# Norm transposes by DMA in a fused encoder layer, with the output norm factors moved into the output weights

**Trace summary.** How to read it: one execution, slowest core, us unless ns; L and a number is a source line. 1 busy time by engine, 2 the same in 40 slices (tenths; PEclk the granted TensorE clock), 3 DMA queues, 4 the chain that set the end, 5 groups by cost and what they waited for, 6 DMA issues and landing times.

```text
span 841.3 us, 15771 instructions; the slowest of 8 cores (833.8 to 841.3 us)
## 1 busy us (share of the span) xinstructions
PE 771.6 (92%) x4822; PEld 439.8 (52%) x4822; DVE 575.3 (68%) x1007; ACT 517.1 (61%) x995; POOL 241.2 (29%) x303
## 2 busy tenths in 40 slices
PE   1979899898977987999999999999999999999995
PEld 0334444444444544666666444467777677644442
DVE  3579999999997786888888211178888888821111
ACT  3189898898887898677777211176776766721111
POOL 3200203004031233455554200034444444410000
PEclk9979999999998999999999999999999999999998
DMA  7992253433564767878775663334344343204333
GB/s 184 173 216 66 76 138 90 119 82 102 111 128 103 149 107 121 188 126 138 134 132 101 139 124 51 50 51 71 56 77 68 60 77 65 38 16 67 51 51 50
DMA packets 31747, 83.00 MB, mean 99 GB/s; under 512 B 11952, under 2 KB 12720, under 8 KB 30768
## 3 DMA queue, kind: packets, MB, share of 16 engines
q0 software_dynamic: 15216, 56.14, 41.0%
q1 hardware_dynamic: 16448, 25.85, 9.9%
HBM read 99.67 MB, written 20.62 MB: 143 GB/s over the span
## 4 chain that ended last, share of the span: by engine, by line
PE 70%; DVE 9%; issue 8%; DMA 6%; ACT 5%; POOL 1%; DVEq 0%; ACTq 0%; SPq 0%; POOLq 0%
PE ps L1002 36%; PE ps L1036 21%; PE ps L662 5%; PE ps L742 3%; DMA sb_xio<-x 3%; PE ps L1006 3%; DMA sb_r<-w_in 2%; DMA h<-sb_hn2T 2%; DVE sb_arena L1731 1%; DVE sb_arena L1560 1%; DVE sb_arena L1633 1%; PE ps L673 1%; DVE sb_xio L1739 1%; DVE sb_sm L1583 1%; DVE sb_hn2T L1578 1%
## 5 line engine op out<-in xcount | busy, mean ns | idle before, releaser
L1002 PE MATMUL ps<-sb_hn2T,sb_xio 128*128 128x343 bf16 (+1 forms) x2304 | 350.8, 311 | 5.2 <-DVE sb_arena L2025 3.1
L2025 DVE SCALAR_TENSOR_TENSOR sb_arena<-ps,sb_cst,sb_arena 128x341 f32<-128x341 f32 (+2 forms) x576 | 303.5, 591 | 53.5 <-ACT sb_arena L1486 53.4
L1002 PEld LDWEIGHTS ps<-sb_hn2T,sb_xio 128*128 128x128 bf16 x2304 | 222.5, 98 | 117.5 <-issue 6.8
L1486 ACT ACTIVATE sb_arena<-ps,sb_cst 128x341 f32<-128x341 f32 (+2 forms) x288 | 186.4, 654 | 76.8 <-PE ps L1002 51.2
L512 POOL TENSOR_TENSOR sb_arena<-sb_arena 128x342 bf16<-128x342 f32 x144 | 131.2, 915 | 203.5 <-ACT sb_arena L1460 173.1
L1036 PE MATMUL ps<-sb_r,sb_arena 128*128 128x512 bf16 x816 | 176.4, 379 | 0.0
L1036 PEld LDWEIGHTS ps<-sb_r,sb_arena 128*128 128x128 bf16 x816 | 79.8, 98 | 95.9
L2051 DVE SCALAR_TENSOR_TENSOR sb_bc<-ps,sb_smf,sb_bc 128x1024 f32<-128x1024 f32 x17 | 21.8, 1284 | 155.4 <-ACT sb_smf L1513 155.4
L1508 ACT ACTIVATE sb_xio<-ps 128x1024 bf16<-128x1024 f32 x17 | 17.4, 1024 | 142.8 <-PE ps L1036 142.8
L662 PE MATMUL ps<-sb_arena,sb_r 128*128 128x512 bf16 (+1 forms) x480 | 99.3, 363 | 2.6 <-DVE sb_arena L1571 1.5
L1460 ACT ACTIVATE sb_arena<-sb_arena 128x342 f32<-128x342 f32 x144 | 70.9, 496 | 2.5 <-DVE sb_arena L2025 2.4
(11 more groups left out here) (120 smaller groups left out, 638.7 us busy)
## 6 DMA issues: line engine op xcount, KB each, us to landing
sb_xio<-w_up POOLq DMA_DIRECT2D x48, 512.0 KB, 5.8
sb_xio<-x SPq DMA_DIRECT2D x17, 512.0 KB, 7.6
sb_xio<-x POOLq DMA_DIRECT2D x17, 512.0 KB, 6.1
y<-sb_xio SPq DMA_DIRECT2D x17, 512.0 KB, 3.7
y<-sb_bc POOLq DMA_DIRECT2D x17, 512.0 KB, 5.4
sb_r<-w_down POOLq DMA_DIRECT2D x12, 512.0 KB, 7.5
sb_r<-w_in POOLq DMA_DIRECT2D x4, 1024.0 KB, 19.3
h<-sb_hn2T SPq DMA_DIRECT2D x9, 256.0 KB, 3.3
```

The source lines that it names most:

```text
L1002: m = pe.matmul(bk[:, 0:n + 2], lhsT=wup[j % 3][:, kt, hb * 128:(hb + 1) * 128], rhs=hn2T[:, kt, t0:t0 + n + 2], start=(kt == 0), stop=(kt ...
L1486: act.activation(out=acc[:, 0:nq], in_=B[BANK[u] + i][:, 0:nq], func=AF.Identity, scale=C("wcf", 1, cc * 3), bias=C("bcf", 1, cc)).then_in ...
L2025: dve.scalar_tensor_tensor(out=acc[:, 0:nq], in0=bk[:, tap:tap + nq], scalar=C("wcf", 1, cc * 3 + tap), in1=acc[:, 0:nq], op0=ALU.mult, op ...
```

**Timings so far.**

| what | value |
|---|---|
| time, median of 3 runs | 842.08 us (841.73 to 842.36) |
| profiled execution, time | 842.36 us |
| its span on the slowest core | 841.3 us (cores: 833.8 to 841.3) |
| TensorE matmul busy | 771.6 us, 92% |
| VectorE busy | 575.3 us, 68% |
| ScalarE busy | 517.1 us, 61% |
| GpSimd busy | 241.2 us, 29% |
| DMA moved | 83.00 MB, mean 99 GB/s |

**Reference program.**

```python
hn = rmsnorm(x, g_pre1)
z = hn @ w_in                       # gate | xa | u | v, 512 columns each
xa_c, new_conv = causal_dwconv(xa, conv_prev, w_conv_a, b_conv_a)
h, h_last = rg_lru(xa_c, h0, w_r, b_r, w_i, b_i, lam, reset_first)
ya = rmsnorm(h * jax.nn.gelu(gate_a), g_out_a)
vn = layernorm(v, g_v, b_v)
yb = rmsnorm(spatial_gate(u, vn, w_s, b_s), g_out_b)
mix = jnp.concatenate([ya, yb], axis=-1) @ w_o
x = x + rmsnorm(mix, g_post1)
hn2 = rmsnorm(x, g_pre2)
up = hn2 @ w_up
upc, new_ffn = causal_dwconv(up, ffn_prev, w_conv_f, b_conv_f)
f = (jax.nn.gelu(upc[..., :D_FF]) * upc[..., D_FF:]) @ w_down
x = x + rmsnorm(f, g_post2)
```

**Modification.**

- The norm transposes of tiles 4 to 16 of the first norm, and of all tiles of the second, are DMA transposes issued by SyncE, from xnb into hnT, hn2T or the staging tile. Those of tiles 0 to 3 of the first norm stay on TensorE with VectorE's copy.
- hn2T's data start at column 16, not 2, with the two halo columns just ahead.
- ScalarE's square for the second norm writes its unused elements into the xnb tile that the norm will fill, not into hn2T or the staging tile.
- w_o is loaded as float32 by SyncE in four parts (into the room of hn2T), and GpSimd multiplies it by the gains g_out_a and g_out_b into bf16. VectorE's write of yT is then a product of two tensors, two tiles in one instruction.
- The identity is loaded as float32 by SyncE and cast by VectorE.
- The orders of calls of all engines, NORM_SEQ and RING_SEQ are rearranged.

```diff
-HCOLS = 2 + NPH + NSS
+HOF = 16
+HCOLS = HOF + NPH + NSS
...
+    wof = [hn2T[:, :, :].rearrange("p a b -> p (a b)")[:, 4096 * i:4096 * i + 4096].bitcast(F32).rearrange("p (a b) -> p a b", a=2)
+           for i in range(2)]
...
+    def norm_done(n):
+
+        w, t = KIND[n]
+        if w == 1 and t < 4:
+            return p_tr, t + 1
+        if w == 1:
+            return m_hn1[n % 2], hn1_landed(t, n % 2)
+        return m_hn2[n % 2], hn2_landed(t, n % 2)
...
+    def sp_norm1(t):
+
+        k, s = block_of(t)
+        n = NORM[(1, t)]
+        sp.wait_ge(v_xn, n + 1)
+        if k > 1:
+            sp.wait_ge(p_g, 4 * (k - 1))
+            sp.wait_ge(p_u, 4 * (k - 1))
+            sp.wait_ge(p_xa, 4 * (k - 1))
+            sp.wait_ge(p_v, tiles_of(k - 2)[-1] + 1)
+        sp.dma_start_transpose(out=hnT[k % 2][:, :, s * 128:(s + 1) * 128], in_=xnb[n % 2][:, :]).then_inc(m_hn1[n % 2], 16)
+
+    def sp_norm2(t):
+
+        n = NORM[(2, t)]
+        sp.wait_ge(v_xn, n + 1)
+        if t > 8:
+            sp.wait_ge(m_h2, 16 * (t - 8))
+        dst = hn2T[:, :, hcol(t):hcol(t) + 128] if t in TILES[0] else stg[:, :, :]
+        sp.dma_start_transpose(out=dst, in_=xnb[n % 2][:, :]).then_inc(m_hn2[n % 2], 16)
+
     def sp_h2(t):
-        sp.wait_ge(v_hn2, t + 1)
-        sp.dma_start(out=h2_d[:, :, hcol(t) - 2:hcol(t) + 126], in_=stg[:, :, :]).then_inc(m_h2, 16)
+        par = NORM[(2, t)] % 2
+        sp.wait_ge(m_hn2[par], hn2_landed(t, par))
+        sp.dma_start(out=h2_d[:, :, hcol(t) - HOF:hcol(t) - HOF + 128], in_=stg[:, :, :]).then_inc(m_h2, 16)
...
-    def pool_wo(k2):
-        pool.dma_start(out=wo_sb[:, 4 * k2:4 * k2 + 4, :], in_=wo_d[:, 4 * k2:4 * k2 + 4, :]).then_inc(m_wo[k2], 16)
+    def pool_wg(i):
+
+        pool.wait_ge(m_cst, 16)
+        pool.wait_ge(m_wo[i % 2], 16 * (i // 2 + 1))
+        for z in range(2):
+            kt = 2 * i + z
+            gain = C("goa", 1, kt) if kt < 4 else C("gob", 1, kt - 4)
+            pool.tensor_scalar(out=wo_sb[:, kt, :], in0=wof[i % 2][:, z, :], scalar1=gain, scalar2=None, op0=ALU.mult).then_inc(l_wg, 1)
...
     def pool_a():
-        pool_ident()
         pool_win(1)
         pool_ws()
         pool_win(0)
         pool_wri()
-        pool_win(2)
-        pool_win(3)
-        pool_wo(1)
         pool_tp(0, 0)
         pool_tp(0, 1)
         pool_tp(0, 2)
-        pool_wo(0)
         pool_tp(0, 3)
+        pool_win(2)
+        pool_win(3)
+        pool_wg(0)
+        pool_wg(1)
...
     def act_pre2(k, s):
         t = tiles_of(k)[s]
         act.wait_ge(m_ac[t % NXO], 16 * (t // NXO + 1))
-        if t > 8:
-            act.wait_ge(m_h2, 16 * (t - 8))
-        junk = hn2T[:, :, hcol(t):hcol(t) + 128] if t in TILES[0] else stg[:, :, :]
-        act.activation(out=junk, in_=xo[t % NXO].rearrange("p (a b) -> p a b", a=8), func=AF.Square,
+        n = NORM[(2, t)]
+        if n >= 2:
+            act.wait_ge(*norm_done(n - 2))
+        act.activation(out=xnb[n % 2][:, :], in_=xo[t % NXO], func=AF.Square,
                        accum_out=SM(k, "ssq2", s)).then_inc(a_s2, 1)
...
     def dve_xn(which, t):
...
         if n >= 2:
-            dve.wait_ge(p_tr, n - 1)
+            dve.wait_ge(*norm_done(n - 2))
...
-        src, gain = ((ya, "goa"), (yb, "gob"))[g]
+        src = (ya, yb)[g]
         dve.wait_ge(a_rg, 2 * k + 2 - g)
-        for j in (2 * h, 2 * h + 1):
-            dve.scalar_tensor_tensor(out=yT[:, 4 * g + j, 0:N], in0=src[:, j, 0:N], scalar=C(gain, 1, j),
-                                     in1=rg[:, g, 0:N], op0=ALU.mult, op1=ALU.mult).then_inc(v_ys, 1)
+        dve.tensor_tensor(out=yT[:, 4 * g + 2 * h:4 * g + 2 * h + 2, 0:N], in0=src[:, 2 * h:2 * h + 2, 0:N],
+                          in1=rg[:, g, 0:N].unsqueeze(1).to_broadcast([128, 2, N]), op=ALU.mult).then_inc(v_ys, 2)
```

More of the change, by code:

```diff
@@ L227, in _build @@
     m_wdn = [S("m_wdn%d" % k) for k in range(12)]
+    l_wg = S("l_wg")
+    v_hz = S("v_hz")
+    v_idb = S("v_idb")
     v_zero, a_lam, v_set, p_cs, v_cs = [S(n) for n in ("v_zero", "a_lam", "v_set", "p_cs", "v_cs")]
-    a_s1, a_l1, a_r1, a_s2, a_l2, a_r2, v_xn, p_tr, v_hn1, v_hn2 = [S(n) for n in (
-        "a_s1", "a_l1", "a_r1", "a_s2", "a_l2", "a_r2", "v_xn", "p_tr", "v_hn1", "v_hn2")]
+    a_s1, a_l1, a_r1, a_s2, a_l2, a_r2, v_xn, p_tr, v_hn1 = [S(n) for n in (
+        "a_s1", "a_l1", "a_r1", "a_s2", "a_l2", "a_r2", "v_xn", "p_tr", "v_hn1")]
+    m_hn1 = [S("m_hn1_%d" % par) for par in range(2)]
+    m_hn2 = [S("m_hn2_%d" % par) for par in range(2)]
     p_v, v_bs, v_ag, a_lv, a_rv, v_nm, a_vn, l_vb, l_vs = [S(n) for n in (
@@ L287, in x_landed, with hn1_landed, hn2_landed @@
         return 16 * (1 if t < NXI + NXO else t // NXI)
+    def hn1_landed(t, par):
+        return 16 * sum(1 for was in range(4, t + 1) if NORM[(1, was)] % 2 == par)
+    def hn2_landed(t, par):
+        return 16 * sum(1 for was in range(t + 1) if NORM[(2, was)] % 2 == par)
+    def norm_done(n):
[5 more added lines that the diff above has]
+        return m_hn2[n % 2], hn2_landed(t, n % 2)
     def sp_load(t):
@@ L336, in sp_a @@
         sp_load(7)
+        sp_norm1(4)
+        sp_wo(0)
+        sp_gains()
         sp_load(8)
+        sp_norm1(5)
+        sp_norm1(6)
+        sp_norm1(7)
+        sp_wo(1)
+        sp_wo(2)
+        sp_wo(3)
         sp_load(9)
         sp_load(10)
+        sp_norm1(8)
         sp_load(11)
-        sp_gains()
         sp_load(12)
+        sp_norm1(9)
+        sp_norm1(10)
         sp_load(13)
-        sp_load(14)
+        sp_norm1(11)
+        sp_norm1(12)
         sp_store(0)
         sp_store(1)
+        sp_load(14)
+        sp_load(15)
+        sp_norm1(13)
+        sp_norm2(0)
+        sp_norm2(1)
+        sp_load(16)
         sp_store(2)
         sp_store(3)
-        sp_load(15)
+        sp_norm2(2)
+        sp_norm2(3)
+        sp_norm1(14)
+        sp_norm1(15)
+        sp_norm1(16)
         sp_store(4)
         sp_store(5)
+        sp_norm2(4)
+        sp_norm2(5)
         sp_store(6)
-        sp_load(16)
         sp_store(7)
+        sp_gvb()
+        sp_norm2(6)
+        sp_norm2(7)
         sp_store(8)
         sp_store(9)
+        sp_norm2(8)
         sp_store(10)
         sp_h2(8)
-        sp_gvb()
+        sp_norm2(9)
+        sp_store(11)
         sp_h2(9)
+        sp_norm2(10)
         sp_h2(10)
-        sp_store(11)
         sp_vns()
-        sp_h2(11)
+        sp_norm2(11)
         sp_store(12)
         sp_store(13)
+        sp_h2(11)
+        sp_norm2(12)
         sp_h2(12)
+        sp_norm2(13)
+        sp_store(14)
         sp_h2(13)
+        sp_norm2(14)
         sp_h2(14)
-        sp_h2(15)
-        sp_h2(16)
-        sp_store(14)
         sp_store(15)
         sp_store(16)
+        sp_norm2(15)
+        sp_h2(15)
+        sp_norm2(16)
+        sp_h2(16)
     def sp_program():
@@ L386, in sp_program @@
         sp.wait_ge(m_h2, 16 * 9)
-        sp.dma_start(out=hn2T[:, :, 2:HCOLS], in_=h2_d[:, :, :]).then_inc(m_h2l, 16)
+        sp.dma_start(out=hn2T[:, :, HOF:HCOLS], in_=h2_d[:, :, :]).then_inc(m_h2l, 16)
         sp.wait_ge(v_fs, 48)
@@ L504, in pool_unit @@
             pool.wait_ge(p_wo, 17)
-            pool.wait_ge(p_tr, 34)
+            pool.wait_ge(p_tr, 4)
+            for par in range(2):
+                pool.wait_ge(m_hn1[par], hn1_landed(16, par))
+            for par in range(2):
+                pool.wait_ge(m_hn2[par], hn2_landed(16, par))
             pool.wait_ge(p_ss, 10)
@@ L563, in pool_a @@
         pool_acc(1, 1)
-        pool_acc(1, 2)
-        pool_acc(1, 3)
         pool_tp(3, 0)
         pool_tp(3, 1)
+        pool_acc(1, 2)
         pool_tp(3, 2)
         pool_tp(3, 3)
+        pool_tp(4, 0)
+        pool_acc(1, 3)
+        pool_wup_first(0)
+        pool_wup_first(1)
         pool_acc(2, 0)
         pool_acc(2, 1)
+        pool_vs()
+        pool_tp(4, 1)
         pool_acc(2, 2)
-        pool_tp(4, 0)
-        pool_tp(4, 1)
+        pool_vs2()
         pool_tp(4, 2)
-        pool_wup_first(0)
-        pool_wup_first(1)
-        pool_vs()
         pool_tp(4, 3)
         pool_acc(2, 3)
-        pool_vs2()
+        pool_acc(3, 0)
+        pool_acc(3, 1)
+        pool_acc(3, 2)
+        pool_unit(0, 0, 0)
+        pool_unit(0, 0, 1)
+        pool_unit(0, 0, 2)
         pool_wup_first(2)
         pool_wup(0, 3)
[L584 to L588, removed]
         pool_unit(0, 1, 0)
@@ L664, in pe_proj, with pe_block @@
         m.then_inc(last_sem, 1)
+    def pe_block(k):
+        if k == 0:
+            pe.wait_ge(v_hn1, 4)
+        else:
+            for par in range(2):
+                if hn1_landed(tiles_of(k)[-1], par) > 0:
+                    pe.wait_ge(m_hn1[par], hn1_landed(tiles_of(k)[-1], par))
     def pe_v(k, s):
         t = tiles_of(k)[s]
-        pe.wait_ge(v_hn1, t + 1)
+        if t < 4:
+            pe.wait_ge(v_hn1, t + 1)
+        else:
+            par = NORM[(1, t)] % 2
+            pe.wait_ge(m_hn1[par], hn1_landed(t, par))
         if t == 0:
@@ L805, in pe_a @@
```

(389 more changed lines are left out.)

372 lines of the change are left out of this document (128 added, 244 removed), and 32 rows, old and new, of tables (NORM_SEQ, RING_SEQ).

**Forecast.** VectorE was taken to set the mixer's pace, with TensorE close behind, and TensorE alone to bind from 350 us on. The sum was 842 - 24 (mixer gain) + 7 (given back) = 825 us, range 809 to 850.

**Outcome.** The edit cost 1.4% of the run time.

The changed kernel took 856.15 us (849.66 to 899.68, 4 runs) against 842.11 us (841.73 to 842.36, 4 runs) before; the ratio is 1.0141, 95% interval 1.0084 to 1.0199, so it is about 12 us slower. Ratios leave out executions in which one die ran disturbed (the 899.68 us is one), medians and ranges do not. Two things stand out besides the time: the executions spread, and so do the cores. Here is the changed kernel's list of cores (span, mean granted clock); before, all eight lay between 833.8 and 841.3 us.

The account below looks back on a forecast made before the run.

Parts of the forecast that it names:

- Removed from VectorE, 25 us: In the mixer, 30 of 34 PSUM copies (20.6 us) and double-width yT writes (4.7 us) relieve VectorE by 25 us.
- Removed from TensorE, 20.8 us: 30 of 34 groups of eight norm transposes leave TensorE, 20.8 us of 23.6 us.
- The two are one gain of about 24 us: In the mixer, VectorE's 25 and TensorE's 21 us overlap: one gain of about 21 to 25 us, not 46.
- Given back, 7 us, most can be hidden: DMA transposes' longer way, SyncE's order, two xnb tiles and later w_in groups cost 7 us; most transpose time hidden.
- Squares no longer wait for the store, that shortens the late chain: Second norm's squares no longer wait for the store of h, 3.3 us each; the late chain shortens a little.
- GpSimd's multiplications lie beside the path: GpSimd's eight multiplications of w_o lie beside the path; the sum has no separate term for them.
- The rival that the prediction named: Mixer: thirty transposes over 10 us each, in three-quarters-full DMA engines, set the pace; about 858 us; chance of slower 0.23.

**Why the prediction was wrong.**

The prediction was 825 us; the kernel took 856, outside the range of 809 to 850.

**Main cause of the slowdown.** It is the second norms of tiles 8 to 16, nine of the thirty transposes that went to DMA. With only these nine put back on TensorE and VectorE, at places in TensorE's order where each norm is ready, the ratio to the kernel before fell from 1.0141 (1.0084 to 1.0199) to 1.0020 (1.0000 to 1.0040), 10 of the 12 us lost.

These nine pass through one staging tile. By DMA, each transpose waits for the store of the tile before, each store for the transpose, and every step shares the DMA engines with GpSimd's weight and x loads. On the slowest core these steps follow one another from 265.8 to 349.1 us, when unit 18 of the up-projection, the first that waits for all norms, starts; before, it started at 337.0. With a second staging tile instead, the ratio fell to 1.0065.

The wait at the end of that chain is only a part of the 12 us. These are two of TensorE's waits on that core from 250 to 400 us (us in total, times, longest), L1083 being the up-projection:

```profile
PE ps L1083 <- DVE sb_arena L2071: 18.8, 6, 7.5
...
PE ps L1083 <- DMA sb_hn2T<-sb_arena: 4.7, 1, 4.7
```

At unit 18 TensorE stood 4.7 us for the last transpose. Ahead of it, it stood 18.8 us at units whose PSUM banks VectorE had not read yet, 3.1 us in the kernel before. The longest of these waits, 7.5 us, goes back to ScalarE, which waited 5.1 us for a load of x; that load took 15.2 us beside the transpose of 16.2 us, where the median of these loads was 6.1 us before. So two paths led to TensorE, the wait for the norms, and slow DMAs beside the transposes with ScalarE waiting for them. How the 12 us divide between them no run shows.

The kernel's text adds one thing. TensorE reads the norms of tiles 8 to 16 only from unit 72 on, after they have been loaded back. It waits for them at unit 18 because that unit is the first to write the PSUM bank that the transposes of the kernel before used. In the changed kernel these norms use no PSUM bank, but the wait was kept. No run took it out; on the slowest core it was those 4.7 us.

**"Removed from VectorE, 25 us".** Right in size: the copies fell by 20.6 us and the writes of yT by 4.8. VectorE's busy time fell by less, 575.3 to 557.9 us, in part since other work grew, the convolution most, by 3.6 us.

**"Removed from TensorE, 20.8 us".** Nearly right: the eight-piece transposes fell from 23.6 to 4.0 us. But its busy time fell only 10.4 us. A part of that is the clock: in the last stretch before unit 18, 318.0 to 349.2 us, TensorE was busy 18.3 of 31.2 us at a granted clock of 0.81, a mean over its two levels of 2.4 and 1.2 GHz, and the up-projection's matmuls took 353.3 us in all, 350.8 before. The rest is not attributed.

**"The two are one gain of about 24 us".** This is the step that failed first: that relief of VectorE and TensorE moves the end of the mixer forward. From 50 to 250 us of the slowest cores, before and then after (window, us, then busy us and instructions of TensorE, its weight loads, VectorE, ScalarE and GpSimd, granted clock, DMA share, GB/s):

```profile
50.00:250.00 200.00, 180.93 (x1012) 87.37 (x1013) 191.14 (x268) 176.97 (x320) 35.38 (x30) 0.97 0.45 110
```

```profile
50.00:250.00 200.00, 165.98 (x797) 73.44 (x794) 174.70 (x219) 168.35 (x306) 66.31 (x40) 0.97 0.66 149
```

VectorE's idle time went from 8.9 to 25.3 us (200 less its busy time, the third pair), TensorE's from 19.1 to 34.0. TensorE had 15 us less work in this window and 15 us more of idling, and nothing ended earlier: the first unit of the up-projection started at 267.2 us (before 263.4), the last norm at 333.7 (before 333.5). A share of 96% said that VectorE was full, and it was; but relieving it only helps if what feeds it and what it feeds can move up. They could not: VectorE scaled the first output projection's result 12 us later than before (at 115.4 us, before at 103.0). Ahead of that projection the slowest core's chain (start us, length us, what) has w_o's load and GpSimd's multiplication of it, L517:

```profile
68.90 9.87 DMA sb_hn2T<-w_o
79.22 3.88 POOL sb_r L517
...
94.56 7.20 POOL sb_r L517 x2
101.90 5.24 PE ps L851 x16
```

TensorE has two long waits there, 3.9 us for the multiplication and 7.7 us for VectorE's cast ahead of the recurrence's r and i matmuls of the second block. In the new order these matmuls stand ahead of the first output projection, before they stood behind it. No run took that delay away alone: with w_o loaded directly into bf16 by GpSimd's queue and no multiplication, the projection was as late. Even with the nine late transposes back on TensorE, and 21 still by DMA, the kernel was no faster than before (1.0020). So the missing gain is shown; whether the multiplication, the new order or the fuller DMA engines (their share went from 0.45 to 0.66) ate it stays open.

**"Given back, 7 us, most can be hidden".** The transpose's time was well guessed from the store's 3.3 us where no other queue is at work (2.7 us); beside GpSimd's loads it took up to 16.2. Hidden it was not: from the start of the last norm to unit 18 it took 3.5 us before and 15.4 on the slowest core after. Where the sum allowed 7 us for everything, the nine late transposes alone cost 10.

**"Squares no longer wait for the store, that shortens the late chain".** It didn't: the wait moved to the transpose, which waits for the same store, and ScalarE now waits for transposes (8.4 us from 225 to 350 us). With the squares written to a tile that nobody reads the ratio was 1.0089 (1.0061 to 1.0117), which is not clear of 1.0141.

**"GpSimd's multiplications lie beside the path".** They took 3.57 us each and were on the slowest core's chain from 79.2 us to the first output projection, and for one of them TensorE waited 3.9 us. Over the mixer the mean of VectorE's convolution steps went from 694 to 753 ns; six of them beside two multiplications took 6.05 us, and five behind the last multiplication 3.40.

**The rival that the prediction named** had all thirty transposes at over 10 us each setting the pace, 858 us. That the time came near is luck: the medians are 3.5 us (first norm) and 5.3 us (second), and it took nine tiles and one buffer. The DMA share that it called the end of the mixer is that of 350 to 400 us, behind the mixer (0.78).

**What to carry to other kernels.**

When work moves from an engine to a DMA, look first for where its buffer is single and its result is needed at once: there the DMA's whole time from issue to landing counts, and its worst value beside other queues, not the median. Busy time saved in a full engine is a gain only if the work that feeds it can start earlier; read that from what comes before the stage, not from the busy share. When the way of a result changes, look at every wait for it again: one may have guarded something, here a PSUM bank, that the new way doesn't use. Here the cores drifted apart (21 us, 8 before), and a DMA was on the path of the slow ones; such a spread is worth following. When one kind of work goes back into an engine's fixed order, place it by the trace: the same edit was 866 us at guessed places and 845 at measured ones.

**What the runs showed of the hardware.**

- A DMA transpose of a 128x1024 bf16 tile took 2.7 us from issue to landing when its queue had the DMA engines to itself, and 16.2 us beside four 512 KB DMAs of GpSimd's queue, two of which took 15.1 us. It mostly occupied SyncE's queue for some 1.25 us, the store of the same 256 KB for 0.53 us; with w_o loaded directly, beside four 1 MB loads of GpSimd's queue, one issue took 13.85 us.
- GpSimd's product of a 128x1024 float32 tile with one factor per partition, to bf16, took 3.57 us on average, where VectorE's two-input product of that size takes 1.06 to 1.10. VectorE's convolution steps (two inputs from SBUF) slowed in the same stretch: six took 6.05 us from 84 us on, five took 3.40 us from 102.7 us on, when the multiplications were over, and in the kernel before six took 4.77 and 4.06 us from 91 and 98 us on. The Trainium skill, "SBUF — State Buffer", Who interferes with whom, says that a VectorE instruction with two SBUF inputs contends with a GpSimd instruction that reads SBUF; the trace agrees with that.
